# First half of the first weights moved from SyncE's DMA queue to ScalarE's, ahead of the early table

## The chip, the cores and the metric

The kernel runs on all 8 cores of one Trainium2 chip. Each core computes its own 64 of the 512 tokens, with no exchange between the cores. The metric is the device time of the slowest core in microseconds; lower is better. The median of 3 runs of the kernel before is 296.99 us (295.69 to 297.59).

## What is computed

One layer of a streaming encoder. The input is normalised, goes through one combined projection whose columns feed four token mixers (pooling, chunked attention, sliding-window attention, spatial gating), then an output projection, a residual with a second normalisation, and a product-key expert layer: each token picks 16 of 16384 experts in each of 8 heads and gathers their rows.

```python
x = layer_norm(x, ln_in_g, ln_in_b)
mix = hybrid_mixer(x, w_in, w_out, ...)        # h = x @ w_in; pool, attention B, attention C, gating; @ w_out
x = layer_norm(ALPHA * x + mix, ln1_g, ln1_b)
ffn = peer_ffn(x, peer_wq, peer_keys, expert_u, expert_v)
#   q = x @ w_q; scores against 2 x 128 keys per head; top 16 of each, top 16 of the sums
#   hidden = x . expert_u[idx]; y = (gate * gelu(hidden)) @ expert_v[idx]
x = layer_norm(ALPHA * x + ffn, ln2_g, ln2_b)
```

## The kernel before

All values are float32. The five engines each have a program of their own, written out in order, and meet at semaphores. Every core holds all 512 tokens of x in an order that puts its own 64 last, as four tiles of 128 tokens (`x_in[:, 0..3, :]`, in the buffer `q_place`).

The first stage works tile by tile. VectorE computes the statistics of a tile in two halves of 512 columns (lines 988 and 991), a mean and variance (975), then, after ScalarE's square root (829), a reciprocal (980) and two normalising instructions, one for each half (999). TensorE transposes the eight 128x128 pieces (463). ScalarE brings the first four of them from PSUM to `x_place` (836) and VectorE the other four (1006), both with scale and bias from the small table `early`. Then TensorE multiplies the tile by the first weights, called VB, into V (482): four chunks use the first half of VB, four the second half, and the transposes of the next x tile stand before the last two chunks. A matmul of float32 shows in the trace as two records, so a chunk is two of them. Ahead of all that TensorE works on zeros (495). Tile 0 arrives as two transfers (`x_left_loaded`, `x_loaded[0]`). V of tile 1 takes a PSUM bank that ScalarE's evacuation of tile 1's first half has to leave first.

Behind this stage TensorE computes the keys, queries and the other projections, the mixers, the output projection and the expert scores. GpSimd then gathers the experts' rows, 8 KB for each of 128 partitions and each of 64 steps, into a ring of 8 buffers (1373); VectorE, ScalarE and TensorE work through them step by step (1248, 911, 1258, 743).

All direct loads are issued by SyncE in the order in which they are written (383), without a wait between the first ones, and run in SyncE's queue in that order. Only `early` is issued by ScalarE (847), which puts it in ScalarE's own queue. The GpSimd gathers have a third queue.

Of the kernel before, what the change touches and what calls it, by code (L numbers as in the profile page):

```python
# [16 lines left out]
P = 128  # L17
# [10 lines left out]
GROUP = 256  # L28
# [113 lines left out]
X_CHUNKS = DC // 2  # L142
# [10 lines left out]
def layer_program(nc, early_in, late_in, ln1_in, rows_ln2_in, x_rolled, w_in, w_out, wq, keys, experts, out):  # L153
    with ExitStack() as ctx:
        def sb(name, shape, dt=F32):
            return ctx.enter_context(nc.sbuf_tensor(name, shape, dt))

        def sem(name):
            return ctx.enter_context(nc.semaphore(name))

        early = sb("early", [P, N_EARLY])
# [7 lines left out]
        w_place = sb("w_place", [P, RING * 2 * D])  # L169
# [126 lines left out]
        early_loaded = sem("early_loaded")  # L296
# [3 lines left out]
        vb_left_loaded = sem("vb_left_loaded")  # L300
# [58 lines left out]
        def bank(name):  # L359
            return psum[:, JOB_AT[name] % BANKS, :]  # L360

        def produced(eng, name):

            eng.wait_ge(pe_job, JOB_AT[name] + 1)

        def evacuated(eng, name):

            eng.wait_ge(evac_sem[JOBS[JOB_AT[name]][1]], evacuations(name))
# [5 lines left out]
        def store(eng, th, half):  # L374
            rows = slice(CHUNK * half, CHUNK * (half + 1))
            eng.dma_start(out[th, rows, :], x1_quarters[th][rows, :]).then_inc(stored, 16)

        block = ctx.enter_context(nc.Block())

        @block.sync  # L380
        def _(sp):
            def load(dst, src, done):
                sp.dma_start(dst, src).then_inc(done, 16)

            def load_w(name):
                at, width = W_AT[name]
                block_in = w_in[at * P:(at + DC * width) * P].rearrange("(p n) -> p n", p=P)
                load(w_place[:, at:at + DC * width], block_in, w_loaded[name])

            def load_x(tb):  # L390
                load(x_in[:, tb, :], x_rolled[tb * P:(tb + 1) * P, :], x_loaded[tb])

            def load_wq(hp):
                load(q_place[:, hp * PAIR:(hp + 1) * PAIR], wq[hp, :, :], wq_loaded[hp])

            def load_vb(half, done):
                n = X_CHUNKS * GROUP
                block_in = w_in[half * n * P:(half + 1) * n * P].rearrange("(p n) -> p n", p=P)
                load(w_place[:, half * n:(half + 1) * n], block_in, done)

            load(x_in[:, 0, 0:512], x_rolled[0:P, 0:512], x_left_loaded)
            load(x_in[:, 0, 512:D], x_rolled[0:P, 512:D], x_loaded[0])
            load_vb(0, vb_left_loaded)
            load_x(1)
            load_vb(1, w_loaded["VB"])
            load_x(2)
            load_w("KB")
            load_x(3)
            load_w("QU")
            load(late, late_in, late_loaded)  # L410
            load_w("KCA")
            load_w("VCDV")
            load(w_out_sb, w_out, w_out_loaded)
            load(ln1_sb[:, :, :], ln1_in, ln1_loaded)
            load_wq(0)

            produced(sp, ("S", 1))
            load(keys_sb[0], keys[0], keys_loaded[0])
            load_wq(1)

            produced(sp, ("xT", TB - 1, 1))
            load_wq(2)

            evacuated(sp, ("sgu",))
            evacuated(sp, ("pool",))
            load_wq(3)

            produced(sp, ("PVB",))
            load(keys_sb[1], keys[1], keys_loaded[1])

            sp.wait_ge(late_out_done, 1)
            load(spread_ln2, rows_ln2_in, rows_ln2_loaded)

            sp.wait_ge(out_ready, 1)
            for half in range(2):
                store(sp, 0, half)
            sp.wait_ge(out_ready, 2)
            store(sp, 1, 0)
            sp.wait_ge(stored, 64)
# [382 lines left out]
        def _(act):  # L822
            def evac(name, out_ap, in_ap, func=ACT.Copy, **kw):
                produced(act, name)
                nc.scalar.activation(out_ap, in_ap, func, **kw).then_inc(act_evac, 1)  # L825

            def ln_std(n, rows=slice(0, P)):
                act.wait_ge(var_ready, n + 1)
                nc.scalar.activation(std[rows, n, 0:1], mean_var[rows, n, 1:2], ACT.Sqrt, bias=eps[rows, :])\
                    .then_inc(std_ready, 1)  # L830
# [10 lines left out]
            def v_half(tb):  # L841
                evac(("V", tb), v_b[:, tb, :], bank(("V", tb))[:, 0:GROUP])

            act.wait_ge(eps_set, 1)

            nc.scalar.activation(std[:, LN_2, 0:1], eps[:, :], ACT.Sqrt)
            act.dma_start(early[:, :], early_in).then_inc(early_loaded, 16)
            ln_std(LN_IN)
            act.wait_ge(early_loaded, 16)
            for tb in range(TB - 1):  # L850
# [647 lines left out]
```

## Time and profile before

| | |
|---|---|
| median of 3 runs | 296.99 us (295.69 to 297.59) |
| profiled execution | 295.13 us |
| its span on the slowest core (core 5) | 293.4 us |
| spans of the 8 cores | 290.2 to 293.4 us |
| PE, DVE, ACT, POOL busy | 59%, 59%, 20%, 31% of the span |
| data moved by that core | 93.04 MB, mean 317 GB/s |
| share of DMA in the chain that ended last | 45%, of it 42% gathers of experts, 3% `w_in` |

The span runs from the first to the last instruction of a core. Busy shares are means over stages with different limits, so the rows that follow are taken from the stage that the change touches and from the stage behind it that waits for the first experts.

### The profile page before, as it was taken

How to read it: one execution, taken by the hardware profiler on the slowest of the kernel's cores; microseconds unless marked ns; L12 is line 12 of the kernel's file. 1: busy time of each engine (PE TensorE's matmuls, PEld its weight loads, DVE VectorE, ACT ScalarE, POOL GpSimd, SP SyncE). 2: the span in 40 equal slices, each digit the busy share in tenths (PEclk: the TensorE clock that was granted, in tenths of full speed). 3: DMA queues.
4: the chain of work that ended last, by engine and by line, in shares of the span. 5: the costliest groups of instructions: out<-in, count | busy, mean ns of one | idle time of the engine just before them, and what ended most of it. 6: DMA issues, size and time to landing. Idle time of an engine off the chain costs nothing.

```text
span 293.4 us, 4853 instructions; the slowest of 8 cores (290.2 to 293.4 us)
## 1 busy us (share of the span) xinstructions
PE 173.4 (59%) x1957; PEld 110.3 (38%) x1957; DVE 173.3 (59%) x486; ACT 59.2 (20%) x160; POOL 90.5 (31%) x92
## 2 busy tenths in 40 slices
PE   7799999999712594746243826534212533244863
PEld 7686548685401253324121414222101321122651
DVE  3770101843495746987656886666598855644553
ACT  2341202740230321331000221040012100000002
POOL 3000300400165324125545206533321864617000
PEclk9999999999955586855755685755555555555575
DMA  6999999999989999999999999999999999999980
GB/s 156 326 343 323 324 374 299 325 331 343 304 235 290 341 342 340 345 345 342 338 351 333 344 328 280 350 329 341 332 333 345 336 334 345 329 342 328 326 290 20
DMA packets 12893, 93.04 MB, mean 317 GB/s; under 512 B 1604, under 2 KB 1860, under 8 KB 3784
## 3 DMA queue, kind: packets, MB, share of 16 engines
q0 software_dynamic: 9520, 67.11, 68.0%
q1 hardware_dynamic: 3128, 25.55, 26.8%
q8 instruction: 15, 0.25, 0.3%
q10 hardware_dynamic: 224, 0.08, 0.1%
q14 instruction: 6, 0.05, 0.1%
HBM read 92.47 MB, written 0.26 MB: 316 GB/s over the span
## 4 chain that ended last, share of the span: by engine, by line
DMA 45%; PE 27%; DVE 12%; issue 7%; ACT 3%; POOL 3%; SPq 1%; POOLq 0%; DVEq 0%; ACTq 0%
DMA w_place<-in_experts,expert 42%; PE psum L489 6%; PE psum L482 6%; PE psum L743 4%; POOL w_place L1373 3%; DMA w_place<-in_w_in 3%; DVE o_place L1248 3%; PE psum L683 3%; PE psum L624 2%; PE psum L534 2%; DVE diag L1258 1%; ACT active L911 1%; PE psum L511 1%; ACT o_place L825 1%; ACT x_place L836 1%
## 5 line engine op out<-in xcount | busy, mean ns | idle before, releaser
L743 PE MATMUL psum<-w_place,diag 128*32 128x128 f32 x1024 | 65.8, 406 | 105.7 <-DVE diag L1258 105.5
L1373 POOL DMA_INDIRECT w_place<-in_experts,expert x67 | 81.6, 1217 | 134.5 <-PE psum L743 100.0
L743 PEld LDWEIGHTS psum<-w_place,diag 128*32 128x32 f32 x1024 | 36.8, 154 | 133.1 <-DVE diag L1258 130.2
L1248 DVE SCALAR_TENSOR_TENSOR o_place<-w_place,o_place 128x1024 f32<-128x1024 f32 x32 | 39.2, 1225 | 25.0 <-DMA w_place<-in_experts,expert 24.9
L1248 DVE SCALAR_TENSOR_TENSOR o_place<-w_place,x 128x1024 f32<-128x1024 f32 x32 | 39.1, 1222 | 15.4 <-DMA w_place<-in_experts,expert 15.3
L911 ACT ACTIVATE active<-hidden 128x1 f32<-128x1 f32 x64 | 13.0, 202 | 139.6 <-DVE o_place L1248 139.5
L1258 DVE TENSOR_SCALAR diag<-same_token,active,gate 128x32 f32<-128x32 f32 x64 | 25.7, 402 | 20.9 <-ACT active L911 20.9
L482 PE MATMUL psum<-w_place,x_place 128*128 128x256 f32 (+1 forms) x80 | 20.4, 406 | 2.0 <-DMA w_place<-in_w_in 1.7
L489 PE MATMUL psum<-x_place,w_place 128*128 128x128 f32 (+2 forms) x80 | 18.0, 382 | 0.0
L482 PEld LDWEIGHTS psum<-w_place,x_place 128*128 128x128 f32 x80 | 14.7, 190 | 6.6 <-DMA w_place<-in_w_in 2.3
L489 PEld LDWEIGHTS psum<-x_place,w_place 128*128 128x128 f32 x80 | 11.4, 191 | 5.9 <-issue 3.9
L683 PE MATMUL psum<-q_place,o_place 128*32 128x256 f32 x128 | 10.3, 491 | 0.0
L1006 DVE TENSOR_SCALAR x_place<-psum,early 128x128 f32<-128x128 f32 x16 | 5.4, 397 | 7.7 <-PE psum L463 7.7
L1338 POOL TENSOR_TENSOR q_place<-q_place 128x640 f32<-128x640 f32 x1 | 1.3, 1254 | 27.6 <-DMA q_place<-in_late 27.6
L683 PE MATMUL psum<-q_place,x1T 128*32 128x256 f32 x128 | 8.9, 439 | 0.0
L798 PE MATMUL psum<-ident 128*128 128x128 f32 x32 | 8.3, 422 | 0.2 <-DVE diag L1258 0.2
L836 ACT ACTIVATE x_place<-psum,early 128x128 f32<-128x128 f32 x16 | 6.0, 457 | 11.6 <-PE psum L463 11.6
L624 PE MATMUL psum<-o_place,mixT 128*32 128x256 f32 x128 | 7.9, 381 | 0.0
L825 ACT ACTIVATE o_place<-psum 128x256 f32<-128x256 f32 (+2 forms) x15 | 5.0, 370 | 13.9 <-PE psum L683 6.4
L911 ACT ACT_TABLE_LOAD x6 | 7.7, 1283 | 0.1
L798 PEld LDWEIGHTS psum<-ident 128*128 128x128 f32 x32 | 6.7, 300 | 2.1 <-issue 1.6
L683 PEld LDWEIGHTS psum<-q_place,o_place 128*32 128x32 f32 x128 | 5.2, 146 | 4.6 <-issue 3.2
(196 smaller groups left out, 194.2 us busy)
## 6 DMA issues: line engine op xcount, KB each, us to landing
q_place<-in_wq SPq DMA_DIRECT2D x4, 2048.0 KB, 20.2
o_place<-in_w_out SPq DMA_DIRECT2D x1, 4096.0 KB, 44.7
w_place<-in_w_in SPq DMA_DIRECT2D x1, 3072.0 KB, 22.6
w_place<-in_w_in SPq DMA_DIRECT2D x2, 1536.0 KB, 30.7
q_place<-in_x_rolled SPq DMA_DIRECT2D x3, 512.0 KB, 10.2
w_place<-in_experts,expert POOLq DMA_INDIRECT x67, 20.7
w_place<-in_w_in SPq DMA_DIRECT2D x2, 512.0 KB, 8.2
w_place<-in_w_in SPq DMA_DIRECT2D x1, 1024.0 KB, 13.2
```

Of the source, the lines that this page charges most:

```text
L482: last = nc.tensor.matmul(ps[:, 0:width], xT[:, c, tb * P:(tb + 1) * P], w_view(weights)[:, c, :], start=(c == 0), stop=(c == DC - 1))
L489: last = nc.tensor.matmul(ps, w_view(weights)[:, c, chunk * P:(chunk + 1) * P], xT[:, c, tokens], start=(c == 0), stop=(c == DC - 1))
L624: last = nc.tensor.matmul(ps[rows(r), 0:WIDE], mixT[:, c, rows(th)], w_out_sb[:, c, r * WIDE:(r + 1) * WIDE], start=first, stop=end)
L683: last = nc.tensor.matmul(ps[rows(h), 0:2 * P], x1T[th][:, j, r, :], wq_sb[:, 2 * quad + h // 2, 2 * r + j, h % 2, :], start=(j + r == 0), ...
L743: last = nc.tensor.matmul(y_of[2 * s // STEPS][rows(r), i, :], diag[:, s % DIAGS, :], ring[:, s % RING, at:at + HALF_WIDE], start=False, s ...
L798: nc.tensor.matmul(warm_ps, ident, ident, start=True, stop=True)
L825: nc.scalar.activation(out_ap, in_ap, func, **kw).then_inc(act_evac, 1)
L836: nc.scalar.activation(xT[:, c, tb * P:(tb + 1) * P], bank(("xT", tb, 0))[:, c * P:(c + 1) * P], ACT.Identity, bias=ln_in_bT[:, c:c + 1], ...
L911: nc.scalar.activation(active[:, s:s + 1], hidden[:, s:s + 1], ACT.Gelu).then_inc(gelu_done, 1)
L1248: nc.vector.scalar_tensor_tensor(out=products[:, s % 2, :], in0=ring[:, s % RING, 0:D], scalar=1.0, in1=x1_of[2 * s // STEPS], op0=ALU.mul ...
L1258: nc.vector.tensor_scalar(diag[:, s % DIAGS, :], ident4, active[:, s:s + 1], gate[:, s // TOPK, s % TOPK:s % TOPK + 1], ALU.mult, ALU.mult)\
L1373: return nc.gpsimd.indirect_dma_start(out=out, out_offset=None, in_=experts, element_offset=first, in_offset=bass.IndirectOffsetOnAxis(ap= ...
```

## The change

ScalarE's program now begins with two DMA issues: the first half of VB (4 KB for each of 128 partitions, 512 KB) and behind it `early`. Before, it issued `early` only, after a wait for `eps` and its first activation. SyncE's program loses the issue of the first half of VB; the order of its others is the same. `vb_half` gives the destination and the source of a half of VB to both programs. No computation changes.

```diff
+        def vb_half(half):
+            n = X_CHUNKS * GROUP
+            return (w_place[:, half * n:(half + 1) * n],
+                    w_in[half * n * P:(half + 1) * n * P].rearrange("(p n) -> p n", p=P))
+
         block = ctx.enter_context(nc.Block())
...
             def load_vb(half, done):
-                n = X_CHUNKS * GROUP
-                block_in = w_in[half * n * P:(half + 1) * n * P].rearrange("(p n) -> p n", p=P)
-                load(w_place[:, half * n:(half + 1) * n], block_in, done)
+                load(*vb_half(half), done)
 
             load(x_in[:, 0, 0:512], x_rolled[0:P, 0:512], x_left_loaded)
             load(x_in[:, 0, 512:D], x_rolled[0:P, 512:D], x_loaded[0])
-            load_vb(0, vb_left_loaded)
             load_x(1)
             load_vb(1, w_loaded["VB"])
...
+            act.dma_start(*vb_half(0)).then_inc(vb_left_loaded, 16)
+            act.dma_start(early[:, :], early_in).then_inc(early_loaded, 16)
             act.wait_ge(eps_set, 1)
 
             nc.scalar.activation(std[:, LN_2, 0:1], eps[:, :], ACT.Sqrt)
-            act.dma_start(early[:, :], early_in).then_inc(early_loaded, 16)
             ln_std(LN_IN)
             act.wait_ge(early_loaded, 16)
```

SyncE's first transfers before the change (`q_place<-in_x_rolled` is an x tile, `w_place<-in_w_in` are the weights, the first two of them the halves of VB):

```order
L383 DMA q_place<-in_x_rolled 128x512 x2
L383 DMA w_place<-in_w_in 128x1024
L383 DMA q_place<-in_x_rolled 128x1024
L383 DMA w_place<-in_w_in 128x1024
L383 DMA q_place<-in_x_rolled 128x1024
L383 DMA w_place<-in_w_in 128x2048
```

And with it:

```order
L388 DMA q_place<-in_x_rolled 128x512 x2
L388 DMA q_place<-in_x_rolled 128x1024
L388 DMA w_place<-in_w_in 128x1024
L388 DMA q_place<-in_x_rolled 128x1024
L388 DMA w_place<-in_w_in 128x2048
```

The second x tile now stands right behind the two halves of tile 0, and one `128x1024` of weights is gone from between them.

ScalarE's first instructions before the change:

```order
L846 ACT_TABLE_LOAD
L846 ACTIVATE std<-eps 128x1
L847 DMA early<-in_early 128x36
L829 ACTIVATE std<-mean_var,eps 128x1
L836 ACTIVATE x_place<-psum,early 128x128 x4
```

And with it:

```order
L846 DMA w_place<-in_w_in 128x1024
L847 DMA early<-in_early 128x36
L850 ACT_TABLE_LOAD
L850 ACTIVATE std<-eps 128x1
L831 ACTIVATE std<-mean_var,eps 128x1
L838 ACTIVATE x_place<-psum,early 128x128 x4
```

The weights and `early` stand ahead of the table load; the rest is in the same order, three lines further down in the file.

## Rows read from the trace of the kernel before

**Rows 1.** The page: its first line, and the DMA row of its 40 slices, tenths.

```profile
span 293.4 us, 4853 instructions; the slowest of 8 cores (290.2 to 293.4 us)
...
DMA  6999999999989999999999999999999999999980
```

**Rows 2.** Windows of core 5; columns as in the first line.

```profile
core 5: us, PE busy (x) PEld busy (x) DVE busy (x) ACT busy (x) POOL busy (x), PEclk, DMA share, GB/s
4.00:5.00 1.00, 1.00 (x7) 1.00 (x6) 0.50 (x1) 0.00 (x0) 0.00 (x0) 1.00 0.80 181
...
18.00:23.00 5.00, 5.00 (x29) 4.51 (x28) 3.80 (x10) 2.07 (x6) 0.00 (x0) 1.00 0.99 346
...
79.40:82.50 3.10, 0.01 (x3) 0.00 (x0) 2.72 (x18) 2.50 (x5) 2.12 (x2) 0.86 0.43 170
...
81.00:82.00 1.00, 0.00 (x0) 0.00 (x0) 0.86 (x6) 0.94 (x1) 0.92 (x1) 0.82 0.23 93
```

**Rows 3.** Timeline, 77 to 100 us: start, us, engine, line, [idle before <- releaser].

```profile
78.12 0.65 PE L632 MATMUL psum<-x,x_place 128*32 128x128 f32 x16
...
79.53 1.18 POOL L1373 DMA_INDIRECT w_place<-in_experts,expert  x1 [24.59 <-DVE expert L1201]
...
83.35 1.08 PE L736 MATMUL psum<-x_quarters,alpha_ident 32*32 32x128 f32 x16 [3.94 <-DVE o_place L1216]
```

**Rows 4.** Chain that ended last, 0 to 30 us: start, us, what.

```profile
1.26 0.40 SPq L383
...
2.65 9.40 DMA w_place<-in_w_in
...
15.26 2.86 PE psum L482 x12
```

**Rows 5.** Timeline of core 5, 0 to 16 us; a q behind an engine: its queue.

```profile
1.71 0.43 SPq L383 DMA_DIRECT2D w_place<-in_w_in  x1
...
2.18 0.43 SPq L383 DMA_DIRECT2D q_place<-in_x_rolled  x1
...
3.13 0.74 SPq L383 DMA_DIRECT2D q_place<-in_x_rolled  x1
...
5.19 0.69 DVE L991 BATCH_NORM_STATS2 stats<-q_place 128x6 f32<-128x512 f32 x1
...
6.16 0.30 ACT L829 ACTIVATE std<-mean_var,eps 128x1 f32<-128x1 f32 x1 [3.87 <-DVE mean_var L975]
...
6.69 1.00 DVE L999 TENSOR_SCALAR q_place<-q_place,mean_var,std 128x512 f32<-128x512 f32 x2
...
7.38 1.06 PE L463 MATMUL psum<-ident,q_place 128*128 128x128 f32 x8 [0.52 <-DVE q_place L999]
...
8.56 1.36 DVE L1006 TENSOR_SCALAR x_place<-psum,early 128x128 f32<-128x128 f32 x4 [0.87 <-PE psum L463]
...
8.80 1.99 PE L482 MATMUL psum<-w_place,x_place 128*128 128x256 f32 x8 [0.35 <-DMA w_place<-in_w_in]
...
10.09 0.69 DVE L988 BATCH_NORM_STATS2 stats<-q_place 128x6 f32<-128x512 f32 x1 [0.16 <-DMA q_place<-in_x_rolled]
...
12.10 1.13 PE L482 MATMUL psum<-w_place,x_place 128*128 128x256 f32 x4 [1.31 <-DMA w_place<-in_w_in]
12.18 1.00 DVE L999 TENSOR_SCALAR q_place<-q_place,mean_var,std 128x512 f32<-128x512 f32 x2
...
13.07 1.04 PE L463 MATMUL psum<-ident,q_place 128*128 128x128 f32 x8
```

**Rows 6.** Transfers issued at 0.93, 1.26, 1.71 and 3.13 us: KB, us to landing.

```profile
early<-in_early ACTq DMA_DIRECT2D x1, 18.0 KB, 4.1
...
q_place<-in_x_rolled SPq DMA_DIRECT2D x1, 256.0 KB, 3.9
...
w_place<-in_w_in SPq DMA_DIRECT2D x1, 512.0 KB, 7.0
...
q_place<-in_x_rolled SPq DMA_DIRECT2D x1, 512.0 KB, 10.2
```

**Rows 7.** DMA queues, 3.5 to 4.0 us (q1 SyncE's, q10 ScalarE's): packets, MB, share.

```profile
q1 hardware_dynamic: 88, 0.16, 92.4%
q10 hardware_dynamic: 90, 0.01, 15.1%
```

## The prediction

> **What bounds the kernel now.** I read the page first, then the windows, then the chain of waits, then the timeline of the first 18 us, and last the transfers one by one. The page's strip shows a DMA share of 9 tenths in nearly every slice but the first and the last, over a span of 293.4 us [rows 1]. So the kernel moves data nearly always; but its largest part, the rows of the experts, can only start when the first experts are known. The place to look at is therefore not the mean share but a hole in it. From 79.4 to 82.5 us the DMA share is 0.43 and the rate 170 GB/s [rows 2]: the direct loads are running out, and the first gather was issued only at 79.53 us [rows 3]. After that the strip stands at 8 and 9 tenths to the end. A microsecond that the work before 79.53 us gains or loses makes the hole shorter or longer, and nothing later takes it back: the end moves with it, one for one.
>
> Next, what sets that work. I call the halves of the first weights VB0 and VB1. In the chain of waits VB1 is issued at 2.65 us and lands 9.40 us later, at 12.05 us, and from 15.26 us on the chain is TensorE's matmuls of V [rows 4]. From 18 to 23 us PE is busy 5.00 of 5.00 us [rows 2], so from there no transfer is near. The question is only when the transposes of the second x tile (x1, on TensorE at 13.07 us) start.
>
> Two things arrive for them almost together. One is TensorE's own work, V of tile 0: eight matmuls on VB0 from 8.80 us (1.99 us, to 10.79), then a wait of 1.31 us for VB1, then four from 12.10 us. The other is x1 normalised by VectorE: statistics from 10.09 us, after a wait of only 0.16 us for the transfer, and the normalisation from 12.18 us [rows 5]. VectorE does these strictly after its work on tile 0, which ended at 8.56 + 1.36 = 9.92 us. So tile 0 has 0.17 us of slack on VectorE and no more.
>
> **The change part by part.** *The issues.* SyncE loses one DMA issue of 0.43 us, with its gap 0.47 us (1.71 us, then the next at 2.18), so x1, VB1 and all behind them are issued 0.47 us earlier. ScalarE's queue gets one more issue of such a length and has both ahead of its table load. Before its first real work, the square root at 6.16 us, ScalarE stood idle for 3.87 us [rows 5], so 0.4 to 0.9 us more in front cost nothing. The early table now comes behind 512 KB of its own queue. It landed 4.1 us after its issue [rows 6]; it is needed by the evacuation of tile 0, at 8.56 us on VectorE. Behind VB0 it comes with tile 0, which that evacuation needs too, three steps earlier. It costs nothing; if it came later than that, the evacuation would wait for the difference.
>
> *The sharing.* This is the term that counts. Today tile 0's second half lands at 1.26 + 3.9 = 5.16 us, VB0 at 1.71 + 7.0 = 8.71, VB1 at 12.05 and x tile 2 at 3.13 + 10.2 = 13.33 us [rows 4, 5, 6]. Tile 0 has the 16 engines nearly to itself. After the change VB0 stands in the other queue, issued at the same moment. What do the engines do with two queues? The early table shows it. Its packets have 144 bytes (18 KB in 128 rows), those of tile 0 have 2 KB, and between 3.5 and 4.0 us the engines moved 88 packets of SyncE's queue and 90 of ScalarE's [rows 7]. They alternate packet for packet. Today that costs tile 0 hardly anything, as ScalarE's queue moved 0.01 MB in that window. VB0's packets have 4 KB, and there are as many of them as each half of tile 0 has of 2 KB. So by the time tile 0's second half is through, all of VB0 is through as well: tile 0 is late by the time of 512 KB.
>
> The page "DMA: Bandwidth & Descriptors" of the Trainium skill states, in its section on SWDGE, HWDGE and iDMA, that a DMA engine takes its internal queues in turn; the counts of 88 and 90 agree.
>
> How long do 512 KB take here? Four such pieces land between tile 0 and the end of x tile 2: VB0, x1, VB1, x tile 2. Together they took 13.33 - 5.16 = 8.17 us, 2.04 us each. The first, VB0 itself, took 8.71 - 5.16 = 3.55 us, and lies in the worst stretch (181 GB/s from 4 to 5 us [rows 2]); the last took 13.33 - 12.05 = 1.28 us. I take the mean, 2.04 us, since two queues side by side should hide part of the slow stretch, and keep 1.28 and 3.55 us as ends.
>
> *Where it goes.* Tile 0's second half lands at 5.16 + 2.04 = 7.20 us, when its statistics started at 5.19 us: VectorE is 2.01 us late. TensorE gets tile 0 at 7.38 + 2.01 = 9.39 us, works on VB0 from 10.81 to 12.80 us, finds VB1 there (the bytes ahead of it are the same as now, so 12.05 us or sooner) and is free 1.13 us later, at 13.93 us. The wait of 1.31 us for VB1 is gone, but as no gain: the work ahead of it has moved into it. VectorE ends tile 0 at 9.92 + 2.01 = 11.93 us and begins x1 there, 1.84 us later than at 10.09. At tile 0 the transposes followed the start of the normalisation (6.69) by 0.69 us. At x1 it starts at 12.18 + 1.84 = 14.02 us, so the transposes start at 14.71 us instead of 13.07: **1.64 us late**. Late next is ScalarE's evacuation of x1, then V of tile 1 (15.26 us), and with it the whole chain. Nothing takes it back, since PE is full behind it, and the later loads only gain slack.
>
> The sum: +1.6 us on the profiled execution's own 295.13 us (its span of 293.4 and 1.7 around it) gives 296.8. That execution lay 1.9 us below the median of the runs shown, 296.99; on the median I forecast 298.6 us. The ends of the sum are the piece's time less 0.40 us (2.04 - 1.64), so +0.9 us for 1.28 and +3.15 us for 3.55: 297.9 to 300.1.
>
> **The rivals.** *A, the loss is hidden.* 181 GB/s are moved from 4 to 5 us, where 346 are moved from 18 to 23 [rows 2]. If two queues together fill that slow start, 1 MB at 346 GB/s takes 3.0 us, where 512 KB at 181 take 2.9: tile 0 lands when it does today. Or ScalarE's queue is served so late that tile 0 is through first. Then VB1 may come early and TensorE's wait go, but the gain is capped by VectorE: it can begin x1 at 9.92 instead of 10.09, and the transposes can start at 12.18 - 0.17 + 0.69 = 12.70 us instead of 13.07. That is -0.37 us, 296.6 us. Against it: the engines are already busy for 0.80 of that slow microsecond [rows 2], and the rate of 346 belongs to rows larger than 4 KB.
>
> The same page of the skill says, under "Issuing engines are not separate DMA queues", that issuing from several engines only saves the time of the issue. By that rule 0.47 us of issue is all there is to win, and with VectorE's cap the sum by it would be that of A.
>
> *B, slower by more than 1%: the clock.* The matmuls on zeros end 0.52 us ahead of 7.38, at 6.86 us, and TensorE then stands until 9.39 us: 2.5 us. Later in this trace it stops 3.94 us ahead of 83.35, at 79.41 us, and the granted clock of the window from 81 to 82 us is 0.82 [rows 2, 3], so at about 81.6 us it fell to its lower level, 1.2 GHz, 2.2 us after the last matmul. The same could happen at 9 to 10 us. For it speaks the equal length; against it that the stretch ahead (PE busy 1.00 from 4 to 5 us) was dense. The price: sixteen matmuls of one shape took 0.65 us at 78.12 and 1.08 us at 83.35 [rows 3], a factor of 1.66; the two levels allow 2. V of tile 0, 1.99 + 1.13 = 3.12 us, would take 2.06 to 3.12 us more. It has 14.71 - 13.93 = 0.78 us of room, beyond which it decides, so it adds +1.3 to +2.3 us to 1.64: 299.9 to 300.9 us.
>
> *C, the slow end.* Tile 0 is late by VB0's own 3.55 us: +3.15, 300.1 us, just over 1%. TensorE then stands longer, which makes B likelier too.
>
> **How the numbers follow.** The forecast with ends up to +2.9 us has 0.60, A 0.22, B 0.12, C at or beyond +2.9 us without the clock 0.04, something else 0.02. The predicted time is the forecast's, 298.6. The range takes in A's gain with the spread of the runs shown below, and reaches to B's upper price: 295.9 to 300.9. About 1% (3 us) is what a measurement of this kernel can tell from no change. Faster by over 1% has no mechanism here, 0.02; slower by over 1% is C and most of B, 0.14; within 1% is 0.84.
>
> **What the changed profile would show.** The steps are right if the statistics of tile 0's second half start near 7.2 us, VB0 has landed before 8 us, TensorE's wait for VB1 is gone, the transposes of x1 start near 14.7 us, V of tile 1 near 16.9 and the first gather near 81.2 us. A shows in statistics below 5.6 us. B shows in a granted clock below 1.00 between 9 and 15 us and V of tile 0 over 3.12 us long. The prediction is also wrong if tile 0 is late but the first gather is not, since then the chain had slack that I did not see, or if the first gather is late and the end is not.

## The result and the profile after

The changed kernel takes 299.45 us in the median of 4 runs (299.32 to 300.29), the kernel before 297.1 us beside it (295.69 to 297.59). The ratio is 1.0093, with a 95% interval of 1.0054 to 1.0132: slower by 0.9%. A second comparison of the same two kernels, with more runs, gives 1.0132 (1.0107 to 1.0157). In some executions of any of these kernels one die shows a lower clock and the time is some per cent longer; all ratios are taken from the executions without that. The forecast of 298.6 us has the direction, and the range holds the time, but two of its steps did not go as written.

The chain of waits of the changed kernel, 0 to 30 us (start, us, what), to be held against [rows 4]:

```profile
1.27 7.37 DMA q_place<-in_x_rolled
...
8.67 0.70 DVE stats L994
...
10.86 1.94 PE psum L465 x8
12.80 4.48 PE psum L484 x12
...
17.75 1.51 ACT x_place L838 x4
...
19.31 2.86 PE psum L484 x12
```

It no longer leads through VB1 but through tile 0's second half, which is issued at 1.27 us and lands 7.37 us later, at 8.64 us; before it was 5.16. V of tile 1, at 15.26 us in [rows 4], starts at 19.31 us.

The transfers issued at 1.27 and 0.80 us, with KB and time to landing, as in [rows 6], and early:

```profile
q_place<-in_x_rolled SPq DMA_DIRECT2D x1, 256.0 KB, 7.4
...
w_place<-in_w_in ACTq DMA_DIRECT2D x1, 512.0 KB, 6.9
...
early<-in_early ACTq DMA_DIRECT2D x1, 18.0 KB, 7.6
```

VB0 is there at 0.80 + 6.9 = 7.7 us, 1 us before tile 0, with which it is multiplied. The queues of the changed kernel from 4 to 5 us (packets, MB, share), as in [rows 7]:

```profile
q10 hardware_dynamic: 36, 0.15, 79.5%
q1 hardware_dynamic: 32, 0.07, 25.9%
```

Packets come one for one, 36 to 32, but two thirds of the bytes are VB0's.

From the start to the moment when the statistics of tile 0's second half begin, the two queues moved, in the changed kernel (0 to 8.67 us) and in the kernel before (0 to 5.19 us):

```profile
q1 hardware_dynamic: 409, 1.00, 41.9%
q10 hardware_dynamic: 288, 0.54, 25.9%
...
q1 hardware_dynamic: 310, 0.61, 51.7%
q10 hardware_dynamic: 144, 0.02, 2.6%
```

That is 1.54 MB and 0.63 MB. VB0 explains 0.52 MB of the difference. The other 0.39 MB stand behind tile 0 in SyncE's own queue: much of x1 moved before the last packets of tile 0 did.

The same stretch in the timeline of core 5 (start, us, engine, line, and the idle time before with its releaser), against [rows 5]:

```profile
1.73 1.28 ACT L850 ACT_TABLE_LOAD   x1 [1.73 <-PEq L1492]
...
8.67 0.69 DVE L994 BATCH_NORM_STATS2 stats<-q_place 128x6 f32<-128x512 f32 x1 [0.49 <-DMA q_place<-in_x_rolled]
...
9.64 0.29 ACT L831 ACTIVATE std<-mean_var,eps 128x1 f32<-128x1 f32 x1 [6.41 <-DVE mean_var L978]
...
10.86 1.94 PE L465 MATMUL psum<-ident,q_place 128*128 128x128 f32 x8 [4.24 <-DVE q_place L1002]
...
12.65 4.62 PE L484 MATMUL psum<-w_place,x_place 128*128 128x256 f32 x12
12.91 1.37 DVE L1009 TENSOR_SCALAR x_place<-psum,early 128x128 f32<-128x128 f32 x4 [1.75 <-PE psum L465]
14.20 0.68 DVE L991 BATCH_NORM_STATS2 stats<-q_place 128x6 f32<-128x512 f32 x1
...
17.11 1.04 PE L465 MATMUL psum<-ident,q_place 128*128 128x128 f32 x8
```

The eight transposes of tile 0 took 1.94 us where they took 1.06, and V of tile 0 took 4.62 us for its twelve matmuls where they took 1.99 + 1.13 = 3.12. The windows of core 5, columns as in [rows 2], say why:

```profile
9.00:10.00 1.00, 0.00 (x0) 0.00 (x0) 0.60 (x3) 0.29 (x1) 0.00 (x0) 0.73 1.20 348
10.00:13.00 3.00, 2.14 (x9) 1.95 (x10) 1.22 (x4) 0.95 (x3) 0.00 (x0) 0.50 0.97 310
16.00:20.00 4.00, 3.71 (x20) 2.96 (x20) 3.85 (x11) 2.01 (x7) 0.00 (x0) 0.96 1.18 387
...
82.50:83.50 1.00, 0.96 (x20) 0.36 (x12) 0.90 (x7) 0.02 (x1) 0.00 (x0) 1.00 0.08 16
83.50:86.50 3.00, 0.00 (x0) 0.00 (x0) 2.64 (x16) 2.47 (x5) 2.12 (x2) 1.00 0.02 3
...
120.00:290.00 170.00, 79.86 (x1088) 46.22 (x1088) 114.45 (x310) 25.34 (x78) 61.42 (x51) 0.57 0.99 333
```

The granted clock falls to its lower level, 1.2 GHz, within the window from 9 to 10 us, some 2.8 us after the last matmul on zeros (6.62 us), and is back only in the window from 16 us. It fell on all 8 cores, by their windows of 1 us between 2.0 and 3.2 us after the last matmul on zeros. And the hole before the gathers has moved and grown: from 82.5 us, where that of before ended, 16 and then 3 GB/s are moved until 86.5 us. Behind it the rate is 333 GB/s as before. The first gather of core 5:

```profile
83.58 1.18 POOL L1376 DMA_INDIRECT w_place<-in_experts,expert  x1 [24.60 <-DVE expert L1204]
```

That is 4.05 us after 79.53 [rows 3], as the transposes of x1 are 17.11 - 13.07 = 4.04 us late and core 5's span is 297.6 - 293.4 = 4.2 us longer.

### The profile page after: what moved, and what is told of

The parts are those of the page before. It is cut to its first block, busy times and chain, and to the rows that moved or that the text cites. A ratio compares the mean times of both kernels' runs of the same rounds, so it can differ in the third digit from the quotient of the medians.

```text
span 297.6 us, 4853 instructions; the slowest of 8 cores (293.7 to 297.6 us)
## 1 busy us (share of the span) xinstructions
PE 174.5 (59%) x1957; PEld 110.8 (37%) x1957; DVE 172.4 (58%) x486; ACT 59.1 (20%) x160; POOL 87.4 (29%) x92
## 4 chain that ended last, share of the span: by engine, by line
DMA 44%; PE 29%; DVE 12%; issue 7%; ACT 3%; POOL 3%; POOLq 0%; SPq 0%; DVEq 0%; ACTq 0%
DMA w_place<-in_experts,expert 41%; PE psum L484 7%; PE psum L491 6%; PE psum L745 4%; POOL w_place L1376 3%; PE psum L685 3%; DVE o_place L1251 3%; DMA q_place<-in_x_rolled 2%; PE psum L626 2%; PE psum L536 2%; DVE diag L1261 1%; PE psum L465 1%; ACT active L914 1%; PE psum L513 1%; ACT o_place L827 1%
## 5 line engine op out<-in xcount | busy, mean ns | idle before, releaser
L1376 POOL DMA_INDIRECT w_place<-in_experts,expert x67 | 78.5, 1172 | 137.0 <-PE psum L745 102.3
L484 PE MATMUL psum<-w_place,x_place 128*128 128x256 f32 (+1 forms) x80 | 21.9, 431 | 0.3 <-ACT x_place L838 0.3
L484 PEld LDWEIGHTS psum<-w_place,x_place 128*128 128x128 f32 x80 | 16.1, 207 | 5.1 <-ACT x_place L838 0.7
L685 PE MATMUL psum<-q_place,o_place 128*32 128x256 f32 x128 | 11.0, 517 | 0.0
L685 PE MATMUL psum<-q_place,x1T 128*32 128x256 f32 x128 | 9.9, 478 | 0.0
L465 PE MATMUL psum<-ident,q_place 128*128 128x128 f32 x32 | 5.0, 310 | 4.2 <-DVE q_place L1002 4.2
L800 PE MATMUL psum<-ident 128*128 128x128 f32 x32 | 7.2, 375 | 0.3 <-DVE diag L1261 0.3
```

The source lines that it names most:

```text
L465: last = nc.tensor.transpose(ps[:, j * P:(j + 1) * P], x_in[:, tb, c * P:(c + 1) * P], ident)
L484: last = nc.tensor.matmul(ps[:, 0:width], xT[:, c, tb * P:(tb + 1) * P], w_view(weights)[:, c, :], start=(c == 0), stop=(c == DC - 1))
L685: last = nc.tensor.matmul(ps[rows(h), 0:2 * P], x1T[th][:, j, r, :], wq_sb[:, 2 * quad + h // 2, 2 * r + j, h % 2, :], start=(j + r == 0), ...
L800: nc.tensor.matmul(warm_ps, ident, ident, start=True, stop=True)
L1376: return nc.gpsimd.indirect_dma_start(out=out, out_offset=None, in_=experts, element_offset=first, in_offset=bass.IndirectOffsetOnAxis(ap= ...
```

## Experiments

Two things could make up the 4 us: the late tile, or the clock. And the late tile could come from the sharing of two queues or from the bytes ahead of it, whatever the queue. Eleven runs tell these apart. For each: the time as a ratio to the kernel before in the same comparison, and from its profiled execution the means over the 8 cores of three moments: the statistics of tile 0's second half, the transposes of x1, the first gather. The last column is what the ratio is above 1, times the median of before in that comparison (297.1, 295.2, 295.3 or 298.5 us). The rows "VB0 at 2 us", "both halves" and "tile 0 in two queues" come from a chip on which before takes 298.5 us and was not profiled, so their moments are held against those of before on a faster chip; their ratios are not touched by that.

| kernel | statistics | transposes of x1 | first gather (later by) | ratio (95%) | us slower |
|---|---|---|---|---|---|
| before | 4.96 | 12.75 | 79.25 | 1 | |
| changed, first profile | 8.13 | 16.56 | 83.13 (3.9) | 1.0093 (1.0054 to 1.0132) | 2.8 |
| changed, again | 8.24 | 16.69 | 83.37 (4.1) | 1.0132 (1.0107 to 1.0157) | 3.9 |
| early first | 4.84 | 12.84 | 79.44 (0.2) | 0.9999 (0.9982 to 1.0016) | 0.0 |
| VB0 in front, SyncE's queue | 8.07 | 16.16 | 82.80 (3.6) | 1.0136 (1.0116 to 1.0155) | 4.0 |
| changed, wide zeros | 8.26 | 15.72 | 82.48 (3.2) | 1.0104 (1.0067 to 1.0141) | 3.1 |
| before, wide zeros | 5.13 | 15.86 | 82.68 (3.4) | 1.0095 (1.0075 to 1.0115) | 2.8 |
| VB0 behind tile 0's left half | 4.91 | 19.12 | 85.80 (6.6) | 1.0217 (1.0199 to 1.0236) | 6.4 |
| VB0 at 2 us | 5.18 | 14.98 | 81.66 (2.4) | 1.0072 (1.0050 to 1.0093) | 2.1 |
| both halves on ScalarE's queue | 9.32 | 18.00 | 85.18 (5.9) | 1.0145 (1.0125 to 1.0165) | 4.3 |
| tile 0 in two queues | 5.95 | 14.10 | 80.66 (1.4) | 1.0032 (1.0014 to 1.0050) | 1.0 |
| changed, 25 matmuls on zeros | 8.28 | 15.81 | 84.56 (5.3) | 1.0164 (1.0143 to 1.0184) | 4.8 |
| before, 32 matmuls on zeros | 4.83 | 15.91 | 84.85 (5.6) | 1.0202 (1.0176 to 1.0228) | 6.0 |

### The changed kernel again

No edit.

> The changed kernel itself once more, on the chip of the runs beside it, for their comparison. In its first profile every core's first gather was 3.2 to 4.5 us late and the spans of the cores were 2.5 to 4.3 us longer, while the median of its runs was only 1.0093 times that of before. If the chain's lateness goes to the end one for one, the ratio here is 1.012 to 1.014. If part of it is given back, it is 1.009 or less.

1.0132: one for one. The first comparison's 1.0093 has an interval that just meets this one; there the runs of before spread over 1.9 us. In the timeline of core 5 the matmuls on zeros end at 1.11 + 5.51 = 6.62 us, and TensorE stands for 4.24 us:

```profile
1.11 5.51 PE L497 MATMUL psum<-x_place 128*128 128x128 f32 x26 [1.11 <-DVE x_place L1013]
...
10.86 1.94 PE L465 MATMUL psum<-ident,q_place 128*128 128x128 f32 x8 [4.24 <-DVE q_place L1002]
...
12.65 4.63 PE L484 MATMUL psum<-w_place,x_place 128*128 128x256 f32 x12
```

### Each half of the change alone

```diff
+            act.dma_start(early[:, :], early_in).then_inc(early_loaded, 16)
             act.wait_ge(eps_set, 1)
 
             nc.scalar.activation(std[:, LN_2, 0:1], eps[:, :], ACT.Sqrt)
-            act.dma_start(early[:, :], early_in).then_inc(early_loaded, 16)
```

> The other half of the change alone: the early table as ScalarE's first instruction, the first half of VB still third in SyncE's queue. The early table has 0.02 MB, so tile 0 lands as before, the table load moves by 0.4 us under an idle of 3.9 us, and the time is that of before within 0.3%. If the new head of ScalarE's program itself costs anything, it shows here.

0.9999: the new head of ScalarE's program costs nothing. The other way round, VB0 goes to the front of SyncE's own queue in the kernel before, and the queues are not shared:

```diff
+            load_vb(0, vb_left_loaded)
             load(x_in[:, 0, 0:512], x_rolled[0:P, 0:512], x_left_loaded)
             load(x_in[:, 0, 512:D], x_rolled[0:P, 512:D], x_loaded[0])
-            load_vb(0, vb_left_loaded)
```

> The kernel before with the first half of VB at the front of SyncE's own queue, ahead of tile 0, and nothing in ScalarE's queue but the early table. If the cost of the change is the 512 KB ahead of tile 0, whatever the queue, tile 0's second half lands near 8.6 us as in the changed kernel, the clock falls in the same way and the time is about 299.4. If two queues side by side are slower than one (an extra cost of sharing), tile 0 lands a microsecond or more earlier here, near 7.2 us, and the time is near 298.5.

The first: statistics at 8.07 us in the mean against 8.13 and 8.24, and the time the same as the changed kernel's within the intervals. Two queues side by side are neither worse nor better than one queue with VB0 in front. What costs is 512 KB ahead of tile 0. The bytes say the same: when these statistics start, 1.51 MB have been moved in the mean over the cores, 1.52 in the changed kernel and 0.65 before. The clock falls here too, on all cores but core 3. From issue to landing, core 5, VB0 (issued at 0.80) and tile 0's second half (1.7) in this kernel:

```profile
w_place<-in_w_in SPq DMA_DIRECT2D x1, 512.0 KB, 5.0
...
q_place<-in_x_rolled SPq DMA_DIRECT2D x1, 256.0 KB, 6.9
```

### The clock taken out

The changed kernel with more matmuls on zeros:

```diff
-WARM_MATMULS, WARM_COLUMNS = 13, 128
+WARM_MATMULS, WARM_COLUMNS = 25, 128
```

> The changed kernel with 25 matmuls on zeros in front where it has 13, so that TensorE has work until about 9 us while tile 0 is late. If the fall of the granted clock costs time of its own, the clock stays at 1.00 to 16 us, the transposes of tile 0 take about 1.06 us (1.94 in the changed kernel) and those of x1 start about 0.8 us earlier than 17.1 us, and the time falls by about 0.8 us, to 298.6. The rival, that the lateness of tile 0 is the whole cost and the slow matmuls hide behind VectorE, leaves the transposes of x1 at 17.1 us and the time at 299.4.

The clock stays at 1.00 on five cores, and the transposes of x1 are 0.8 us earlier (15.81 for 16.6), yet the first gather is 1.3 us later than in the changed kernel. A new stop sits in the middle of the output projection. Waits of TensorE of core 5 from 66 to 84 us (in total, times, longest):

```profile
PE psum L626 <- issue: 1.8, 1, 1.8
```

It is on all 8 cores (0.9 to 1.9 us) and not there with 13 matmuls. From the transposes of x1 to the first gather it is 68.8 us here, and 66.5 us before and 66.6 in the changed kernel, as the table's columns give it. So this run can't weigh the clock, and the next makes them wider instead of more:

```diff
-WARM_MATMULS, WARM_COLUMNS = 13, 128
+WARM_MATMULS, WARM_COLUMNS = 13, 256
```

> The changed kernel with its 13 matmuls on zeros 256 columns wide in place of 128, so TensorE has work until about 9.4 us without one instruction more (25 narrow ones brought a new stop of 1.6 to 1.9 us in the middle of the output projection, at about 72 us, which this should not have). If the clock's fall has a price of its own, the clock stays at 1.00, V of tile 0 takes 3.1 us for 4.6, the transposes of x1 start about 0.8 us earlier than in the changed kernel beside it and so does the end. If the slow matmuls hide behind VectorE, both kernels give the same time.

On six cores the clock stays at 1.00, on two (0 and 6) it falls. Core 1, timeline:

```profile
7.71 0.69 DVE L994 BATCH_NORM_STATS2 stats<-q_place 128x6 f32<-128x512 f32 x1 [0.95 <-DMA q_place<-in_x_rolled]
...
9.90 1.06 PE L465 MATMUL psum<-ident,q_place 128*128 128x128 f32 x8
...
11.23 2.83 PE L484 MATMUL psum<-w_place,x_place 128*128 128x256 f32 x12 [0.27 <-ACT x_place L838]
...
15.05 1.11 PE L465 MATMUL psum<-ident,q_place 128*128 128x128 f32 x8 [0.99 <-DVE q_place L1002]
```

From tile 0's statistics to the transposes of x1 it is 15.05 - 7.71 = 7.34 us, and 7.34 or 7.35 on each of the six. In the changed kernel beside it the same distance is 8.45 us in the mean (8.20 to 8.86), and 17.12 - 8.67 = 8.45 on core 5. So the clock costs 1.1 us of the chain. TensorE itself waits 0.99 us for VectorE here: part of its slow work hid, but the slow transposes of tile 0 delayed VectorE too. In time the two kernels differ by 0.28%, with intervals that overlap; the price of the clock is shown in the trace, not by the ratio.

### The chain alone delayed

The kernel before, with all transfers as they were, first with 32 matmuls on zeros, then with 13 wide ones:

```diff
-WARM_MATMULS, WARM_COLUMNS = 13, 128
+WARM_MATMULS, WARM_COLUMNS = 32, 128
```

> The kernel before with 32 matmuls on zeros in front where it has 13, so that tile 0's transposes start near 10.9 us in place of 7.4 with all transfers as before and the clock high: a pure delay of the chain by 3.3 to 3.6 us. If the end moves one for one with the first gather, the time is 300.4 to 300.7. The rival, that the chain's delay is partly given back later (the direct loads end at the same moment, the hole in the transfers is filled in part), gives about 299, as the changed kernel's ratio of 1.009 against a first gather 4 us late would suggest.

```diff
-WARM_MATMULS, WARM_COLUMNS = 13, 128
+WARM_MATMULS, WARM_COLUMNS = 13, 320
```

> The kernel before with its 13 matmuls on zeros 320 columns wide, so tile 0's transposes start near 10.9 us instead of 7.4 with all transfers as before, the clock high and no instruction more: a delay of the chain alone by 3.0 to 3.4 us. One for one it gives a time 3.0 to 3.4 us above before (1.010 to 1.0115). If a delay is partly given back behind the first gather, it gives 2 us or less.

The 32 narrow matmuls bring the same stop as the 25, 1.3 to 2.5 us on seven of the 8 cores, so the delay is larger than meant. What holds TensorE there was not tried, but one thing stands beside it in the traces: in all 15 stops TensorE goes on 0.8 to 1.5 us after the end of a 16 KB packet of q8, the queue that the profile calls `instruction`. Such packets move at about the same time in the other kernels too, without a stop. The wide ones delay the transposes of x1 by 3.1 us and the time by 2.8 us (2.2 to 3.4). So a delay of the chain before the gathers is not given back, as far as this interval can tell. The whole table says it: the first gather's lateness and the last column agree within 1.1 us except where both halves were moved (5.9 and 4.3), one of the rows held against another chip.

### When ScalarE's transfer starts

The changed kernel, with VB0 issued only after the left half of tile 0 has landed:

```diff
-            act.dma_start(*vb_half(0)).then_inc(vb_left_loaded, 16)
             act.dma_start(early[:, :], early_in).then_inc(early_loaded, 16)
             act.wait_ge(eps_set, 1)
 
             nc.scalar.activation(std[:, LN_2, 0:1], eps[:, :], ACT.Sqrt)
+            act.wait_ge(x_left_loaded, 16)
+            act.dma_start(*vb_half(0)).then_inc(vb_left_loaded, 16)
```

> The changed kernel, but ScalarE issues the early table first and the first half of VB only once the left half of tile 0 has landed, so ScalarE's queue still carries it and only the moment differs. If what costs is that its packets alternate with those of tile 0, the statistics of tile 0's second half start near 5.2 us, the clock stays high and the time is within 0.5 us of the kernel before, 297. If ScalarE's queue itself is the fault (whatever its moment), V of tile 0 starts more than 2 us later than 8.8 us and the time is near 299.

The first is wrong, and the second right in kind, though its 299 us was too low: this kernel has the highest ratio of the table. Tile 0 is on time (4.91), but VB0, issued at 4.65 us, lands 10.6 us later:

```profile
w_place<-in_w_in ACTq DMA_DIRECT2D x1, 512.0 KB, 10.6
```

Its first packets move in the window from 9 to 10 us (q1 SyncE's queue, q10 ScalarE's); from 5 to 9 us q10 moved nothing:

```profile
q1 hardware_dynamic: 74, 0.28, 76.7%
q10 hardware_dynamic: 14, 0.06, 28.5%
```

By 4.65 us SyncE had issued x1, VB1, x tile 2, the third weights and x tile 3, and ScalarE's queue had to wait although it was empty. It did not wait for all of them: x tile 3, issued by SyncE at 3.84 us, landed only at 17.6 us, behind VB0 at 15.2:

```profile
q_place<-in_x_rolled SPq DMA_DIRECT2D x1, 512.0 KB, 13.8
```

TensorE stands for 6.81 us until VB0 is there, and its clock falls on all 8 cores, so the 6.4 us are the late weights and the clock together.

The next kernel issues VB0 at 2.05 us:

```diff
-            act.dma_start(*vb_half(0)).then_inc(vb_left_loaded, 16)
             act.dma_start(early[:, :], early_in).then_inc(early_loaded, 16)
+            act.wait_ge(alpha_set, 1)
+            act.dma_start(*vb_half(0)).then_inc(vb_left_loaded, 16)
```

> The changed kernel with early first and VB0 issued by ScalarE at about 2.1 us, behind a wait for GpSimd's scaled identity, when SyncE has issued tile 0 and x1 and is at VB1. In the run with VB0 issued at 4.65 us its first packet moved only in the window from 9 us, with what SyncE had issued at the same time. If transfers of both queues start in the order of their issue, tile 0 is on time here (statistics of its second half near 5.0 us), VB0 moves beside VB1 and lands near 11 to 12 us, V of tile 0 starts there instead of at 8.8, the transposes of x1 start 1 to 2.5 us late and the time is 1 to 2.5 us above before. If ScalarE's queue is served at once, VB0 moves beside tile 0 from about 3.5 us, tile 0's second half is 1 to 2 us late and V of tile 0 starts by 10 us.

The first. Tile 0 is on time, VB0 moves from the window of 6 to 7 us on (a single packet came at 5.5), at first 10 packets to SyncE's 60, then beside VB1, 49 to 32:

```profile
q1 hardware_dynamic: 60, 0.22, 69.3%
q10 hardware_dynamic: 10, 0.04, 15.2%
...
q10 hardware_dynamic: 49, 0.20, 65.4%
q1 hardware_dynamic: 32, 0.11, 34.4%
```

It lands at 2.05 + 8.8 = 10.85 us, the matmuls start there, the clock falls on seven cores, and the kernel is 2.1 us slower. So in these kernels a transfer in the second queue begins late once the first queue is filled: over the cores its first packet moves 4.3 to 5.1 us after its issue in the one kernel and 2.9 to 4.2 us in the other, where that of VB0 issued at 0.80 us moves 1.3 to 1.7 us after. Only transfers that have begun alternate. What holds them back is open: strict order of issue fits this kernel, but not x tile 3 in the one before it.

### More and less beside tile 0

Both halves of VB on ScalarE's queue, against the changed kernel:

```diff
-            load_vb(1, w_loaded["VB"])
...
             act.dma_start(*vb_half(0)).then_inc(vb_left_loaded, 16)
+            act.dma_start(*vb_half(1)).then_inc(w_loaded["VB"], 16)
```

> The changed kernel with both halves of VB in ScalarE's queue, 1 MB there beside tile 0's 512 KB. If the queues alternate packet for packet, tile 0's 16 packets of 2 KB an engine meet all 16 packets of 4 KB of VB, and its second half is late by 1 MB: its statistics start near 11 us (8.1 in the changed kernel, 5.0 before). If they share by bytes, tile 0 is late by no more than its own 512 KB, as in the changed kernel, near 8.1 us. Time 301 or more under the first, near 299 under the second.

The statistics start at 9.32 us, between the two. The packets do alternate: 52 to 55 in the window from 3 to 4 us, 57 to 50 from 5 to 6 (SyncE's first):

```profile
q10 hardware_dynamic: 55, 0.23, 72.4%
q1 hardware_dynamic: 52, 0.11, 33.2%
...
q10 hardware_dynamic: 50, 0.18, 60.5%
q1 hardware_dynamic: 57, 0.10, 53.1%
```

But the second 512 KB beside tile 0 made it only 1.1 us later, where the first made it 3.2 us. The bytes moved by the time of these statistics, in the mean over the cores, show in what way the second is cheaper: 0.65 MB before, 1.52 in the changed kernel, 1.82 here (on the other chip). VB0 brought its own 0.52 MB and 0.35 MB more ahead of the last of tile 0; the second half brought only 0.30. At both steps they moved at about 270 GB/s. Why x1, issued behind tile 0, gets so far ahead of tile 0's last packets is open.

Last, tile 0's right half as ScalarE's first transfer (early behind it), VB all in SyncE's queue:

```diff
             load(x_in[:, 0, 0:512], x_rolled[0:P, 0:512], x_left_loaded)
-            load(x_in[:, 0, 512:D], x_rolled[0:P, 512:D], x_loaded[0])
...
+            act.dma_start(x_in[:, 0, 512:D], x_rolled[0:P, 512:D]).then_inc(x_loaded[0], 16)
+            act.dma_start(early[:, :], early_in).then_inc(early_loaded, 16)
             act.wait_ge(eps_set, 1)
 
             nc.scalar.activation(std[:, LN_2, 0:1], eps[:, :], ACT.Sqrt)
-            act.dma_start(early[:, :], early_in).then_inc(early_loaded, 16)
```

> The kernel before with tile 0's right half as ScalarE's first transfer (early behind it) and its left half in SyncE's queue, the weights all in SyncE's. If what matters is only how many bytes stand ahead of or beside tile 0, its second half lands as before or some tenths earlier (VB0 is issued 0.5 us earlier and now runs beside it), and the time is that of before within 0.3%. If the two queues were better at filling the slow start, tile 0 lands 0.5 us or more earlier and the time falls by up to 0.4 us, no more, since the second half of VB caps it. If VB0, in SyncE's queue, now overtakes the right half in ScalarE's, its statistics start 1 us or more later than 5.0 us and the time rises by as much.

The nearest is the third, and only on three cores: on 3, 5 and 7 the statistics start at 7.09 to 7.25 us and the clock falls, on the other five at 4.99 to 5.92. But VB0 did not just overtake the other queue's half: the left half, ahead of VB0 in the same queue, is late as well on core 5 (its statistics start at 6.49 us, 4.50 before). Why only these cores is open. The slowest core sets the time, so it is 1.0 us slower. Two queues did not fill the slow start in any of these kernels, and none is faster than the kernel before.

## Why the prediction was right, and where it was not

**The place and the direction.** Right. The chain leads through the transposes of x1, and their lateness goes to the first gather and to the end one for one (4.04, 4.05 and 4.2 us on core 5). The delayed kernel before confirms it apart from the change.

**The issues and the early table.** Right. The table load moved to 1.73 us, under an idle that is now 6.41 us; early landed at 1.24 + 7.6 = 8.8 us and was first read at 12.05, by ScalarE, whose evacuation comes before the one of VectorE that I had named (8.11 and 8.56 us before). The early table first, alone, gives 0.9999.

**The sharing.** The mechanism is right, packet for packet, but the term was mis-sized: I took 2.04 us for 512 KB, on the ground that "two queues side by side should hide part of the slow stretch". Tile 0's second half came 8.64 - 5.16 = 3.48 us late on core 5, and its statistics 3.2 to 3.3 us late in the mean over the cores. That is the upper end I had kept, VB0's own 3.55 us. With VB0 in front in one queue it is the same 3.1 us, so two queues hide nothing. The mean over four pieces was the wrong value to take: three of them land later, one close behind the other. What I had not counted is that tile 0 is there only with its last packet: 0.87 MB more than before, not 0.52, were moved by the time of its statistics (mean over the cores), in 3.2 us. That the first microseconds are slow is not the whole reason: over the 8 cores the changed kernel moved 213 to 337 GB/s from 4 to 5 us, core 5 the 213 (181 before).

The Trainium skill says on its page "DMA: Bandwidth & Descriptors", under "Queues, rings and completion order", that each DMA engine goes round its queues packet by packet. The 36 packets to 32 agree. The rule of the same page of the Trainium skill, under "Issuing engines are not separate DMA queues", that issuing from several engines only saves the time of the issue, had led me to the sum of rival A. The 0.47 us of issue were saved (VB1 is issued at 2.19 us for 2.65); tile 0 came 3.48 us late all the same.

**From the tile to the transposes.** Right for the high clock. I had 14.71 - 7.20 = 7.51 us from the statistics to the transposes of x1; at the high clock they are 7.34 us.

**The clock.** This was my rival B, with a chance of 0.12, and it happened on every core. Its stand of TensorE had been worked out as 2.5 us from the term that was too small; it was 4.24 us. Its price of 1.3 to 2.3 us was too high; it was 1.1 us. V of tile 0 took 4.62 us, 1.50 more than the 3.12, where I had 2.06 to 3.12 more: the clock was back at about 16.3 us (0.85 in the window from 16 to 17), before V ended at 17.27. On the other side I had left out the slow transposes of tile 0: V started 1.79 us after them (1.33 at the high clock, core 1 with wide zeros). In my own terms that is 1.50 - 0.78 + 0.46 = 1.2 us.

**The sum.** 3.3 us for the statistics less about 0.45 us of slack and distance (7.34 for 12.75 - 4.96 = 7.79) gives 2.8 us, and the clock 1.1 us: 3.9 us, which is the second comparison's 1.32%. The forecast was 1.6 us. The median of 299.45 us stood within 0.9 us of the forecast because the first comparison came out at 1.0093 and not at 1.0132. The range held, and partly by luck: 1.0132 times the 297.1 us of that comparison is 301.0, just outside it. Its middle was too low. Slower by more than 1%, which the second comparison shows, had 0.14 from me.

## What to carry to other kernels

A transfer in a second queue does not come for nothing: it takes its turns, packet by packet, from the one beside it, and large packets take more of the bytes than small ones. At the start of a kernel like this one, where everything waits for one small tile, 512 KB issued ahead of that tile or in the same moment make it late, in either queue. And when such a tile gets later, count what TensorE does in between: if it stands, the work behind it may run at the lower clock, and matmuls on zeros sized for the old gap no longer cover it.

## What the runs showed of the hardware

- Two queues share packet for packet (36 to 32 in a microsecond, 4 KB against 2 KB).
- A small tile is there only with its last packet, and by then much that was issued behind it has moved: 0.48 MB of x1 in the changed kernel (1.00 MB of SyncE's queue less the 0.52 of tile 0, core 5).
- A transfer in the otherwise empty queue, issued at 4.65 us behind five of the other queue's, moved its first packet after 9 us (core 5; 4.3 to 5.1 us after the issue over the cores); issued at 2.05 us, 2.9 to 4.2 us later; issued at 0.80 us, when both queues were empty, 1.3 to 1.7 us later.
- 512 KB ahead of or beside the first tile cost it 3.1 to 3.5 us, in one queue as in two; the next 512 KB cost 1.1 us, as only 0.30 MB more had moved by then.
- The granted clock went to 1.2 GHz 2.0 to 3.2 us after the last matmul on zeros (the 8 cores of the changed kernel), following 4.8 to 5.9 us of dense matmuls, and V of tile 0 took 4.6 us for 3.1 on core 5. The length of the stand alone did not decide it: with VB0 in front, core 3 stood 3.16 us and kept 1.00; in the changed kernel with wide zeros, core 6 stood 1.84 us, went on at 11.46, and its clock fell at about 13.1 us.
- 12 or 19 further small matmuls at the head of TensorE's program brought a stop of 0.9 to 2.5 us in the output projection 60 us later, on 15 of 16 cores, which 13 wider ones did not. The trace puts it down to the issue; its cause was not tried.
